# Hybrid decoder, two layers, eight cores: other order and issue of the first block's weight loads, other order of its output projection

**Profiler page.** One profiled execution on the slowest core, in us unless ns is written; L12 is line 12 of the kernel. 1 busy time (PEld: TensorE's weight loads), 2 busy tenths in 40 slices (PEclk: granted clock), 3 DMA queues, 4 the chain that ended last, 5 costly groups with the idle time before them and its releaser, 6 DMA issues.

```text
span 1739.1 us, 25342 instructions; the slowest of 8 cores (1732.9 to 1739.1 us)
## 1 busy us (share of the span) xinstructions
PE 1645.0 (95%) x10140; PEld 775.0 (45%) x10140; DVE 1069.5 (61%) x1977; ACT 804.8 (46%) x1222; POOL 640.9 (37%) x847
## 2 busy tenths in 40 slices
PE   3888887999999999999999999999999999999998
PEld 1344433544444444454544444454444444444443
DVE  2798557786653355777766637878664434655555
ACT  1666544434468863233345663443556866211110
POOL 2778635543323331225333543253432422100000
PEclk9998689999999999999999999999999999999999
DMA  8604569615272549760451828931636403944433
GB/s 150 86 8 66 79 140 167 100 25 82 32 130 37 119 77 178 106 90 7 67 75 23 145 46 170 161 49 25 92 52 124 70 5 53 202 73 73 73 49 109
DMA packets 128677, 148.53 MB, mean 85 GB/s; under 512 B 9248, under 2 KB 96816, under 8 KB 128560
## 3 DMA queue, kind: packets, MB, share of 16 engines
q0 software_dynamic: 107168, 106.42, 42.8%
q1 hardware_dynamic: 21392, 40.50, 7.5%
HBM read 236.53 MB, written 16.78 MB: 146 GB/s over the span
## 4 chain that ended last, share of the span: by engine, by line
PE 84%; DVE 7%; POOL 4%; ACT 2%; DMA 2%; issue 1%; DVEq 0%; SPq 0%; POOLq 0%
PE ps L2173 34%; PE ps L2153 17%; PE ps L1137 13%; PE ps L2064 7%; PE ps L1907 4%; PE ps L1955 4%; DVE s_hT L1129 2%; PE ps L1508 2%; DMA s_mix<-w_in 1%; DVE s_hT L2090 1%; PE ps L2136 1%; DVE s_x L2228 0%; PE ps L1666 0%; PE ps L1120 0%; POOL s_pt L1936 0%
## 5 line engine op out<-in xcount | busy, mean ns | idle before, releaser
L2173 PE MATMUL ps<-s_hT,s_ring 128*128 128x512 bf16 x2816 | 666.4, 381 | 1.9 <-DVE s_uu L1978 1.2
L2173 PEld LDWEIGHTS ps<-s_hT,s_ring 128*128 128x128 bf16 x2816 | 261.6, 98 | 302.6 <-issue 17.4
L2153 PE MATMUL ps<-s_act,s_ring 128*128 128x512 bf16 x1408 | 338.2, 380 | 4.3 <-DVE s_act L2217 1.6
L2228 DVE TENSOR_TENSOR s_x<-s_x,ps 128x512 f32<-128x512 f32 x384 | 254.7, 684 | 77.2 <-PE ps L2153 75.4
L2200 ACT ACTIVATE s_sg<-ps 128x512 f32<-128x512 f32 x176 | 104.7, 596 | 353.1 <-PE ps L2173 352.6
L2211 DVE SCALAR_TENSOR_TENSOR s_sg<-s_sg,ps 128x512 f32<-128x512 f32 x176 | 120.6, 685 | 194.1 <-ACT s_sg L2200 193.7
L2153 PEld LDWEIGHTS ps<-s_act,s_ring 128*128 128x128 bf16 x1408 | 129.5, 98 | 152.7 <-issue 7.8
L1137 PE MATMUL ps<-s_hT,s_x 128*128 128x512 bf16 x768 | 183.7, 389 | 7.7 <-DMA s_x<-w_in 7.5
L2217 DVE SCALAR_TENSOR_TENSOR s_act<-s_sg,ps 128x512 bf16<-128x512 f32 x176 | 120.7, 686 | 78.6 <-PE ps L2173 77.6
L1137 PEld LDWEIGHTS ps<-s_hT,s_x 128*128 128x128 bf16 x768 | 75.4, 100 | 99.7 <-issue 8.5
L1925 ACT ACTIVATE s_pt<-ps,s_cF 128x1024 bf16<-128x1024 f32 (+2 forms) x116 | 97.2, 861 | 40.3 <-PE ps L1907 39.7
(11 more groups left out here) (304 smaller groups left out, 2392.2 us busy)
## 6 DMA issues: line engine op xcount, KB each, us to landing
s_ring<-ffn_w_gate POOLq DMA_DIRECT2D x22, 1024.0 KB, 15.3
s_ring<-ffn_w_up POOLq DMA_DIRECT2D x22, 1024.0 KB, 11.0
s_ring<-ffn_w_down POOLq DMA_DIRECT2D x22, 1024.0 KB, 10.6
s_x<-w_in POOLq DMA_DIRECT2D x12, 1024.0 KB, 19.0
xspill<-s_x SPq DMA_DIRECT2D x8, 1024.0 KB, 10.4
s_x<-xspill SPq DMA_DIRECT2D x8, 1024.0 KB, 10.0
out<-s_x SPq DMA_DIRECT2D x32, 256.0 KB, 5.2
s_x<-xT SPq DMA_DIRECT2D x12, 512.0 KB, 10.6
```

Of the source, the lines that this page charges most:

```text
L2153: i = e.run(e.matmul(ps[:, k, :], wd[:, jb, c * 128:(c + 1) * 128], actr[:, a % NACT, :], start=(jb == 0), stop=(jb == n - 1)))
L2173: i = e.run(e.matmul(ps[:, k, :], wt[:, c, jb * 128:(jb + 1) * 128], hT[:, S // 2, s, c, :], start=c == 0, stop=c == 7))
L2228: e.run(e.tensor_tensor(x, x, ps[:, e.bank('dn', p, S, c), :], ALU.add)).then_inc(*e.mark('xa', p, S, c))
```

**Timings so far.**

| what | value |
|---|---|
| time, median of 3 runs | 1760.06 us (1741.75 to 1944.46) |
| the profiled execution's own time | 1740.66 us |
| its span (slowest core) | 1739.1 us; cores 1732.9 to 1739.1 us |
| PE busy | 1645.0 us, 95% of the span |
| DVE, ACT, POOL busy | 61%, 46%, 37% |
| chain that ended last | PE 84%, DVE 7%, POOL 4%, ACT 2%, DMA 2% |
| the DMA engines from 0 to 43 us | 0.82 busy, 150 GB/s |

**Computes.**

```python
def reference(x, ...):
    for i in range(2):
        h = rms_norm(x, norm1_w[i])
        proj = h @ w_in[i]                        # (b, 2048, 2564)
        pa, pb, pc, pd = jnp.split(proj, IN_SPLITS, axis=-1)
        ya = gmlp_mixer(pa, ...)                  # gating MLP over chunks of 128
        yb = ssd_mixer(pb, ...)                   # conv of 4 taps, then Mamba-2 state space scan
        yc = pool_mixer(pc, ...)                  # trailing means over 2, 4, 8, 16
        yd = diff_attn_mixer(pd, ...)             # differential attention, ALiBi bias
        mix = jnp.concatenate([ya, yb, yc, yd], axis=-1)
        x = x + mix @ w_out[i]
        h = rms_norm(x, norm2_w[i])
        x = x + (silu(h @ ffn_w_gate[i]) * (h @ ffn_w_up[i])) @ ffn_w_down[i]
    return x
```

**Modification.** In the first block the loads were issued as D, constants, V, then a wait until V had landed, then B, the small parameters, A and C. They are now issued as D, constants, B, V, the small parameters, A, C, with no wait for a landing among them. In the first block's first slab, the output projection now takes columns 4 to 7 of x's eight column blocks before 0 to 3, and the load of that second half of w_out is issued first, as soon as the last projection by D is done; the first half's load still waits for the first slab's state space output, since its buffer is in use until then. The rehearsal's rate for DMAs, its count of their bytes, its seeds and four priorities are others, and so every engine's merged order may differ. One further wait orders the scaling of q and k after a parameter.

```diff
     def dma_start(self, out, in_):
-        n = 1
+        n = 4
         for st, cnt in out.ap:
             n *= cnt
-        return Step(0.95 if self.name == 'pool' else 0.1, kb=n * 4 / 1000.0)
+        if list(out.ap)[-1][1] < 16:
+            n *= 64
+        return Step(0.95 if self.name == 'pool' else 0.1, kb=n / 1000.0)
...
-SEEDS = (417, 7175, 4656, 713, 3269, 8418, 9923, 9834, 3002, 2771, 5218, 4970, 2575, 1209, 1255, 1382, 482, 3359)
+SEEDS = (3829, 2631, 9792, 4629, 9000, 6127, 5726, 4664, 6310, 6303, 1280, 7167, 6448, 8916, 7973, 5320, 6007, 523, 3796, 1206, 7862, 6635, 3037, 4664, 641, 5162, 4963, 6856, 9780)
...
-    state = {'table': None, 'mode': None, 'dma': 0.0}
+    state = {'table': None, 'mode': None, 'dma': 3.0}
...
-                    state['dma'] = max(t, state['dma']) + s.kb / 250.0
+                    state['dma'] = max(t, state['dma']) + s.kb / 300.0
...
-SOON = {'gating': 250.0, 'pooling': 80.0, 'trunk': 30.0, 'queries': 60.0}
+
+FIRST_LOADS = 'dbvac'
+SECOND_X = 0
+FIRST_LANDED = {'a': ('wA', 0), 'b': ('wB2', 0), 'c': ('wC', 0, 1), 'd': ('wD', 0), 'v': ('wV', 0, 0)}
+SOON = {'gating': 280, 'pooling': 140, 'trunk': 100, 'queries': 40}
...
-            self.wo = [list(range(8)), list(range(8)) if first else [4, 5, 6, 7, 0, 1, 2, 3]]
+            self.wo = [[4, 5, 6, 7, 0, 1, 2, 3] if first else list(range(8)), list(range(8)) if first else [4, 5, 6, 7, 0, 1, 2, 3]]
...
-                e.wait_ge(*e.at('wD', 0))
+                e.wait_ge(*e.at(*FIRST_LANDED[FIRST_LOADS[SECOND_X]]))
...
         for b, B in enumerate(blocks):
             if B.first:
-                load_d(b, B)
-                e.run(e.dma_start(out=cB[:], in_=cb_d)).then_inc(*e.landed('cb', 0))
-                load_v(b, B)
-                yield
-                e.wait_ge(*e.at('wV', 0, 1))
-                load_b(b, B)
-                yield
-                yield from param_loads(0)
-                load_a(b, B)
-                load_c(b, B)
-                yield
+                load = {'a': load_a, 'b': load_b, 'c': load_c, 'd': load_d, 'v': load_v}
+                for n, k in enumerate(FIRST_LOADS):
+                    if n == 0:
+                        e.wait_ge(*e.at('xa5', 0))
+                    load[k](b, B)
+                    if n == 0:
+                        e.run(e.dma_start(out=cB[:], in_=cb_d)).then_inc(*e.landed('cb', 0))
+                    yield
+                    if n == 2:
+                        yield from param_loads(0)
...
             if B.first:
+                e.wait_ge(*e.at('dp', b, 7))
+                e.run(e.dma_start(out=B.wO[1][1], in_=w_out_half(B, 1))).then_inc(*e.landed('wO1', b))
+                yield
                 e.wait_ge(*e.at('mixB', b, 0, 1))
                 e.run(e.dma_start(out=B.wO[0][0], in_=w_out_half(B, 0))).then_inc(*e.landed('wOf', b))
-                yield
-                e.wait_ge(*e.at('dp', b, 7))
-                e.run(e.dma_start(out=B.wO[1][1], in_=w_out_half(B, 1))).then_inc(*e.landed('wO1', b))
                 yield
...
+                e.wait_ge(*e.at('par', B.li, 0))
                 e.wait_ge(*e.at('qrs', b, d))
```

More of the change, by code:

```diff
@@ L293, in urgency @@
         steps = parts[e][k][n]['steps']
-        way[x] = way.get(x, 0.0) + sum(s.dur for s in steps) + sum(2.0 + s.kb / 250.0 for s in steps if s.kb is not None)
+        way[x] = way.get(x, 0.0) + sum(s.dur for s in steps) + sum(2.0 + s.kb / 300.0 for s in steps if s.kb is not None)
         r = ranks[e][k]
@@ L816, in sp_mix @@
                     e.wait_ge(*e.at('mixB', b, 1, 1))
-                    e.wait_ge(*e.at('wo', b, 0, 7))
+                    e.wait_ge(*e.at('wo', b, 0, B.wo[0][-1]))
                 for half in (1, 0) if s else (0, 1):
@@ L903, in load_d @@
                 e.wait_ge(*e.at('bp', b, 1, 7))
-            else:
-                e.wait_ge(*e.at('xa5', 0))
             e.run(e.dma_start(out=B.wD, in_=win_piece(B.li, 1796, 512))).then_inc(*e.landed('wD', b))
```

**Forecast.** The prediction took PE as the bound, nearly full from 348 us, with gains possible only in the opening and around the first output projection. 1740.66 - 4 - 3 = about 1734 us, range 1716 to 1758.

**Outcome.** The edit hardly moved the run time (+0.49%).

| | before | changed |
|---|---|---|
| median of 21 runs each | 1743.54 us | 1751.80 us |
| ratio changed : before | | 1.0049, 95% interval 1.0036 to 1.0061 |
| profiled execution, time | 1740.66 us | 1749.67 us |
| span of the slowest core, all cores | 1739.1; 1732.9 to 1739.1 | 1747.9; 1740.3 to 1747.9 |
| mean span of the eight cores | 1736.2 us | 1744.4 us |

The change makes the kernel slower by 0.49%, about 8.5 us. Executions in which the cores of one die ran visibly throttled are left out of every ratio and of all that is said of waits and spans; for two of the experiments this leaves two executions each.

The account below looks back on a forecast made before the run.

Parts of the forecast that it names:

- PE would take B's columns where it had waited for V: Opening: B, queued from about 13 us, gives PE work during its 7.50 us wait for V; 4 us gained.
- the DMA engines had at most 5.3 us of slack: Opening: DMA engines 0.62 busy, slack 0.38 x 14 = 5.3 us, so weights come at most about 5 us earlier.
- the projection could start up to 12 us earlier: First output projection, begun at 198.54 us: starts up to 12 us earlier with the other half there; 3 us regained.
- the new merged order may give or take some 6 us: Every engine's merged order: may give or take some 6 us; nothing counted for it in the sum.
- The way to the other side: Attention and state space scan: start late behind B, PE idles some 15 us more at reduced clock; 1755 us.
- what the first block gains reaches the end: From 348 us: PE nearly full, 86.74 of 87 us, so the first block's gain on PE should reach the end.

Follow-up runs that it names:

- new seeds alone: Changed kernel with its loads and its rehearsal's own, too early landings kept, only the seeds searched anew: 1745.8 us, ratio to before 1.0020.
- The opening's landings alone: Changed kernel, its rehearsal given the traced landing times of the first block's loads, seeds searched anew: 1743.9 us, ratio to before 1.0006.
- laying out the opening alone: Changed kernel, only work its rehearsal begins before 80 us reordered for the traced landings, all later order kept: 1750.4 and 1758.8 us.
- the one told both landings: Changed kernel, its rehearsal given the opening's traced landings and an up tile landing 27 us after issue, seeds searched anew: 1734.4 and 1735.65 us.

**Why the prediction was wrong.**

The prediction was 1734 us, 7 us faster than the one execution of 1740.66 us that it started from; the measured ratio is 1.0049 (1.0036 to 1.0061), 8.5 us slower, 1751.8 us against 1743.5.

**The main cause.** The order of every engine's work is fixed before the run by a rehearsal in the host program, and the order that the change's rehearsal made is what costs the time. It was laid out for B and V landing 11 to 15 us before they do (B's two pieces at 29.5 and 36.5 us, landed at 40.2 and 51.2; V at 40.0, landed at 52.6). With exactly the changed kernel's loads and output projection, but the order laid out for about the measured landings of the opening and for a late feed-forward tile (27 us after its issue; the changed kernel's trace has 18 to 25), the kernel took 1734.4 and 1735.65 us, 16 us less than the changed kernel and below every execution of the kernel before. So a kernel with these loads and this projection can be faster than the one before, and the order of the work around them made the changed one slower.

What of the order it is, is shown only in part. In the opening it is the landings: in both kernels whose rehearsal was told them PE did attention's first scores at 33.6 to 37.0 us, before B, and had 33.1 and 33.9 us of waits before 87 us; in both of those compared whose rehearsal had them too early (the changed one, and the one with new seeds alone) the scores came at 51.2 to 57.1 us, behind B, and the waits were 40.9 and 41.2 us. In the time it is less clear. Of the 16 us, 6.0 came with another search of the seeds alone (1745.8 us), which also had no core waiting for that tile. The opening's landings alone gave 1743.9 us, no more than 1.9 us below that, and only with the tile's landing too did the rest come. Each of these is one search, and two searches for the same assumptions already lay 6 us apart, so how much of the last 10 us is the landings' and how much the luck of the search stays open. The split of the 8.5 us between the opening and the luck of the seeds is not settled either: with new seeds and the opening as long as in the changed kernel the loss was 0.20% (0.09 to 0.31). The rehearsal of the kernel before was also off, by 7 us for B, and no run laid its loads out for their measured landings, so the old loads may have as much to gain. The rehearsal's new rate for DMAs and its new priorities were in every one of these kernels; their share isn't known.

**That PE would take B's columns where it had waited for V, with 4 us gained: the step that failed.** It replaced one wait of 7.5 us by two, of 8.1 and 7.0 us. PE's waits before 87 us rose on every core, from a mean of 30.9 to 41.2 us. B is four times V's bytes and shared the DMA engines with the second slab of x (with that slab held back B landed 7 and 10 us earlier). What the prediction didn't look at is what stood behind B in the order: the norm sums of q and k, ready some 9 us before they ran, the rest of D's projections with attention's first scores, and the second slab's norm, finished at 82.6 us where it had been 69.2. None of it ran ahead of the matmul whose weights were missing. Over the whole span PE's waits rose from 85.3 to 97.2 us (means of eight cores), 10.4 of these 11.9 us before 87 us, and the mean span by 8.2 us. The row that showed the wait for V showed only its length; the length of the next wait depends on what is queued behind it.

**That the DMA engines had at most 5.3 us of slack: right as a bound, useless as a gain.** The 0.62 busy that it was worked out from is that of the slowest core alone; on the other seven the DMA engines were 0.72 to 0.96 busy from 31 to 45 us, which leaves 0.6 to 3.9 us. The last load of the opening landed at 67.6 us, before at 68.7. An earlier issue moved waits within the queue and gave PE nothing by itself.

**That the projection could start up to 12 us earlier, with 3 us regained: the mechanism was right, its size too small, and the time didn't show it.** With the projection taking columns 0 to 3 first again and nothing else changed the kernel took 9.7 us more. But the state space output on which the projection waits came 24 us later than before (its load was released at 210.2 and not at 186.4 us), so the projection began at 207.2 us and not at 198.5, and the saving only covered part of that.

**That the new merged order may give or take some 6 us, with nothing counted for it: the term that decided.** The 6 us were too small as well: between two orders for the same loads and the same projection lay 16 us. One part of it is a new wait. The second up projection tile is issued at 241.2 us instead of 213.5, since its buffer comes free with the state space work, and lands 18 to 25 us after its issue (14 to 24 before); four cores waited 1.9 to 4.0 us for it, none did before. Their mean span was 1746.1 us and that of the other four 1742.7, and the time is the slowest core's. In the kernel whose rehearsal was told the opening's landings, the four cores that waited for up tiles, 4.9 to 6.4 us there and 3.1 to 5.6 us again past 1000 us, averaged 1738.5 us and the others 1730.1.

**The way to the other side was named nearly as it came:** V and its dt columns stand behind B, attention and the state space scan start late, PE idles more, 1755 us. Attention's first scores came at 56.2 us instead of 49.4. But with V back in second place and no wait for its landing the kernel was no better, 1750.3 us, with 40.8 us of waits in the opening. V's place was not the thing either. With all loads as before and the rest of the change kept, the opening's waits were 30.6 us and the time still 1750.0 us; there all eight cores waited for up tiles, up to 9.2 us.

**That what the first block gains reaches the end: too simple.** PE is full from 348 to 435 us in both kernels (86.7 and 86.2 of 87 us busy). But gains in the opening mostly didn't reach that point. Holding back the second slab of x took 4.3 us of waits out of the opening, with no gain in the time (1754.2 us), and laying out the opening alone took 5.5 us out, with none either (1750.4 and 1758.8 us): waits from 87 to 174 us grew by 2.7 us in the second case, and in both half of the cores still met the late tile. Even in the fastest kernel, the one told both landings, 5.9 of the 7.0 us that it waited less in the opening than the kernel with new seeds alone came back as waits from 87 to 174 us. Over the whole span it waited 4.8 us less and was 12.7 us shorter in the mean of its cores; its granted clock before 87 us was 0.93 and not 0.88, in the mean. So the waits account for less than half of its gain; what the higher clock gave was not worked out.

The price of a wait is more than its length. Eight matmuls behind the wait of 8.12 us took 3.60 us, and eight of the same shape 1.89 us at 60.9 us. The granted clock was 0.50, that is 1.2 of 2.4 GHz, from 40 to 42 us and 1.00 from 60 to 63 us, as the windows of the changed kernel's slowest core show.
```profile
40.00:42.00 2.00, 1.76 (x5) 0.67 (x6) 0.00 (x0) 0.00 (x0) 0.00 (x0) 0.50 0.94 188
...
60.00:63.00 3.00, 3.00 (x16) 1.22 (x15) 0.00 (x0) 1.35 (x3) 1.75 (x3) 1.00 1.18 148
```
The Trainium skill tells in "TensorE: Matmul & The Clock Gate", section "HAM oscillation — how this bites in real kernels", of a kernel whose matmuls start at the low clock after each wait for a DMA. The trace agrees for the two waits for B (0.50 again from 51 to 53 us, behind the wait of 6.95 us); behind the wait for D it shows 1.00 from 27 to 29 us.

**What to carry to other kernels.**

A kernel whose engines follow an order fixed ahead is only as good as the landing times that the order was laid out for: when loads are issued in another order, read their landings from a trace and lay the order out again for them. Here a kernel laid out so was 10 us faster than one from a new search with the wrong landings, with one search for each; make such a control search before you credit a gain to anything but luck. Judge a wait that you mean to fill by what stands behind it in each engine's order, not by its length. And look at every core: here a tile that landed in time on half of them was late on the others, and the slowest one is the time.

**What the runs showed of the hardware that was not expected.**

- The same DMA, the second up projection tile of 1 MB in SBUF, took 18.1 us to land on core 0 of the changed kernel and 25.2 us on core 6, of one execution, issued at 236.9 and 241.2 us. The core that issued it 4 us later got it 11 us later, and waited 4.0 us.
- The dt columns, 8 KB, landed 24.9 us after their issue in the kernel before, V's 512 KB from the same queue, issued 0.9 us earlier, after 16.7 us: these four columns of each row arrived 9 us after the 256 beside them, and B's issue waited for them.
- A transfer issued from SyncE's queue held up one from GpSimd's that had been issued 14 us before it (27 and 12.7 us): without it, B's pieces landed 7 and 10 us earlier.
